# Gate/up products of jobs up to 136 tokens wide, done as two column groups of 64 output rows

## The chip, the cores and the metric

The kernel runs on one core of one Trainium2 chip. The metric is the device time of one execution in microseconds (us), median of several runs. Everything is float32 in and out.

## What is computed

One decoder layer: a causal pooling mixer, a LayerNorm, a sparse expert FFN (top 4 of 32 experts for each of 1024 tokens), a LayerNorm. Nearly all the time goes to the experts:

```python
def expert_ffn(xb, w_gu, b_gu, w_dn, b_dn):      # w_gu: (1024, 2048), w_dn: (1024, 1024) for each expert
    h = xb @ w_gu + b_gu
    g = jnp.minimum(h[..., 0::2], SWIGLU_LIMIT)   # even columns: gate
    up = jnp.clip(h[..., 1::2], -SWIGLU_LIMIT, SWIGLU_LIMIT)   # odd columns: up
    glu = g * jax.nn.sigmoid(SWIGLU_ALPHA * g)
    return ((up + 1.0) * glu) @ w_dn + b_dn

def moe_ffn(x, ...):                              # x: (1024, 1024)
    logits = x @ router_w + router_b
    top_vals, top_idx = lax.top_k(logits, 4)
    gates = softmax(top_vals)
    ...                                           # out[t] = sum over the 4 experts of gates * expert_ffn(x[t])
```

## The kernel before

**Jobs.** After the mixer and the router, which take the first 117 us, the kernel works through jobs. A job is one expert with up to 160 of its tokens. A table computed on the chip orders the jobs by width, and four loops (`WIDTHS`, L603 to L605) run one body each for the widths 160, 144, 136 and 128. In this data 3, 7, 10 and 12 jobs run in them.

**TensorE in a job** (`run_job`, L588). `gate_up` (L527) is called for eight units `u`. A unit is 256 columns of `w_gu`, that is 128 gate and 128 up outputs (`t` = 0 and 1); for each of them eight matmuls (`k`) add into one PSUM bank `ub[r]`, `r` going round four banks. The stationary operand is a 128x128 block of weights `w[:, k, t]`, which is read from the buffer `raw` with a step of two elements (`gate_up_weights`, L306), since gate and up columns alternate; the moving operand is `x_cols[:, k, 0:width]`, the job's tokens. All of it is float32, and the trace shows each such matmul as two pairs of a weight load (LDWEIGHTS, on the row called PEld) and a MATMUL (PE). So a unit is 32 pairs and a job's gate and up products are 256 pairs. After unit 2 come 16 small bf16 matmuls that sort out the next job's tokens (`dispatch`, L504). Then four calls of `down` (L540) with 512 columns moving, 50 pairs in all; between the second and the third, `turn_x` (L514) transposes the next job's tokens. Jobs wider than 128 end in `down_tail` (L557): its matmuls have 32 stationary columns and write to 32 of the PSUM partitions each (`tail_bank[c * TAIL:(c + 1) * TAIL]`), four such column groups in turn, 256 columns moving: 8 pairs of L563 and 64 of L567.

**The other engines.** VectorE waits for each unit (L932), adds the biases and frees the bank (L933), and forms `act`; ScalarE gives the sigmoid (L699) and splits `act` and `w_dn` into two parts for the down products (L705, L711), VectorE the remainders (L912, L918). GpSimd gathers and scatters token rows by indirect DMA (L1053, L1064). SP loads the weights: six loads of 2 MB in a job (`load_weights`, L316), four of `w_gu`, each issued when its two units of the job before are done, and two of `w_dn`, issued when the job before has ended its down products.

Of the kernel before, what the change touches and what calls it, by code (L numbers as in the profile page):

```python
# [32 lines left out]
P = 128  # L33
D = 1024
SEQ = 1024
KD = D // P
# [7 lines left out]
SLOTS = 160  # L44
# [51 lines left out]
def build_program(nc, x, w_mix, mix_scale, ln1, ln2, router_w, router_b, w_gu, w_dn, biases, b_dn, keep,  # L96
# [8 lines left out]
    with ctx:  # L105
        def sb(name, shape, dt=F32):
            return ctx.enter_context(nc.sbuf_tensor(name, shape, dt))
# [10 lines left out]
        x_cols = sb("x_cols", [P, KD, SLOTS])  # L118
# [77 lines left out]
        ub, tb, dispatch_bank, rank_bank = bank[0:4], bank[4:6], bank[6], bank[7]  # L196
# [81 lines left out]
        def out_of(j, u):  # L278

            return j * GU + RING + u + 1  # L280
# [25 lines left out]
        def gate_up_weights(u):  # L306

            return raw[:, u // 2, :, u % 2 * COLS:(u % 2 + 1) * COLS].rearrange("p k (n t) -> p k t n", t=2)
# [93 lines left out]
        def _(pe):  # L402
# [88 lines left out]
            r = rank_bank[:, 0:NT * EXPERTS]  # L491
            pe.matmul(r, tri[:, 0], mask[:, :, :].rearrange("p a b -> p (a b)"), start=True, stop=False)
            for i in range(NT - 1):
                o = rank_bank[:, (i + 1) * EXPERTS:NT * EXPERTS]
                pe.matmul(o, tri[:, 1], mask[:, i:i + 1].to_broadcast((P, NT - 1 - i, EXPERTS)),
                          start=False, stop=i == NT - 2)

            for i in range(NT):
                last = pe.matmul(rank_bank[:, 256:256 + EXPERTS], tri[:, 1], mask[:, i], start=i == 0, stop=i == NT - 1,
                                 skip_group_check=True)  # L500
# [26 lines left out]
            def gate_up(j, u, width):  # L527
                r = u % RING
                pe.wait_ge(s_raw[u // 2], j * 16 + 16)
                pe.wait_ge(s_out_of, out_of(j, u - RING))  # L530
                w = gate_up_weights(u)
                for t in range(2):
                    for k in range(KD):
                        if u == 0 and t == 0 and k % 4 == 0:
                            pe.wait_ge(s_xcol, j * 3 + k // 4 + 2)
                        last = pe.matmul(ub[r][:, t * SLOTS:t * SLOTS + width], w[:, k, t], x_cols[:, k, 0:width],  # L536
                                         start=t == 0 and k == 0, stop=k == KD - 1, skip_group_check=True)
                last.then_inc(s_tile, 1)

            def down(j, n, width):  # L540
# [37 lines left out]
            for n in range(2):  # L578
                last = pe.matmul(rank_bank[0:1, n * P:(n + 1) * P], code[:, n:n + 1], ident, start=True, stop=True)
# [8 lines left out]
            def run_job(j, width):  # L588


                for u in range(GU):
                    gate_up(j, u, width)
                    if u == 2:
                        dispatch(j + 1)
                for n in range(DN):
                    down(j, n, width)
                    if n == 1:
                        pe.wait_ge(s_out_of, out_of(j, GU - 1))
                        turn_x(j + 1)
                if width > P:  # L600
                    down_tail(j)
# [581 lines left out]
```

## Time and profile before

| | us |
|---|---|
| three runs | 1659.94 (1659.88 to 1661.58) |
| the profiled execution | 1658.1 |
| its span, first to last instruction | 1655.8 |
| a job of width 144, from start to start | 48.6 |
| a job of width 136 | 47.3 |
| a job of width 128 | 43.2 |

The profile comes from one execution. Busy time of PE is the union of its matmuls, which overlap: a MATMUL is shown with its whole way through the array (0.28 us for one of 128 columns), while the next starts after 0.11 to 0.14 us. The distance from start to start is therefore what counts, and it is read from a row that merges many equal matmuls (length less one matmul's duration, by the count less one), or from the chain of work that ended last, which gives the merged pieces without overlap. The granted TensorE clock is a share of 2.4 GHz.

### The profile page before, as it was taken

Reading aid. Unit: us, or ns where it says so; the run is one execution under the profiler, and the core shown is the slowest. Engines: PE = TensorE matmul, PEld = TensorE weight load, DVE = VectorE, ACT = ScalarE, POOL = GpSimd, SP = SyncE. Lnnn points to the kernel's source line nnn. Section 1 sums busy time; section 2 is a strip of 40 time slices with the busy share of each in tenths; the row PEclk is TensorE's granted clock in tenths of the full one; section 3 lists DMA queues with packets and bytes.
Section 4 is the critical chain, followed back from the end, with each engine's and each line's share of the span. In section 5 each row is a group of like instructions: output and inputs, shape, how many; then the busy total and the mean of one; then the engine's idle time right before and its main releaser. Section 6 shows DMA issues by size and latency. Waiting matters only on the chain.

```text
span 1655.8 us, 34016 instructions
## 1 busy us (share of the span) xinstructions
PE 1568.6 (95%) x12610; PEld 1450.8 (88%) x12610; DVE 830.9 (50%) x1674; ACT 591.2 (36%) x1044; POOL 370.2 (22%) x588
## 2 busy tenths in 40 slices
PE   6949999999999999999999999999999999999970
PEld 6839998989998899999999999999999999999970
DVE  4655444445544445554444455545555555455546
ACT  3423233333333333333333333334333433343332
POOL 1331110212221121222211212222222222222224
PEclk9979999999999999999999999999999999999995
DMA  9566877789877778988888889889999999999935
GB/s 359 219 238 231 285 257 237 281 284 336 291 271 267 269 283 300 336 300 280 279 281 277 297 301 336 297 281 317 321 319 320 319 319 319 320 318 322 325 85 203
DMA packets 230167, 475.15 MB, mean 287 GB/s; under 512 B 12032, under 2 KB 17520, under 8 KB 230144
## 3 DMA queue, kind: packets, MB, share of 16 engines
q1 hardware_dynamic: 214112, 430.90, 72.2%
q0 software_dynamic: 16032, 43.92, 10.6%
q8 instruction: 17, 0.28, 0.1%
q14 instruction: 6, 0.05, 0.0%
HBM read 439.27 MB, written 35.52 MB: 287 GB/s over the span
## 4 chain that ended last, share of the span: by engine, by line
PE 92%; DVE 3%; DMA 2%; ACT 1%; issue 1%; POOL 1%; SPq 0%; POOLq 0%; DVEq 0%
PE pair L536 60%; PE pair L554 7%; PE pair L553 7%; PE pair L552 7%; PE pair L567 4%; PE pair L524 2%; PE pair L548 1%; PE pair L437 1%; PE pair L510 1%; DVE fin L966 1%; PE pair L563 1%; DMA sum_rows<-y_rows 1%; ACT fin L623 1%; DMA scale_b<-mix_scale 1%; PE pair L519 0%
## 5 line engine op out<-in xcount | busy, mean ns | idle before, releaser
L536 PE MATMUL pair<-x_cols,raw 128*128 128x128 f32 (+3 forms) x8192 | 1004.0, 285 | 0.9 <-ACT x_cols L665 0.9
L536 PEld LDWEIGHTS pair<-x_cols,raw 128*128 128x128 f32 x8192 | 994.0, 196 | 10.3 <-issue 8.2
L932 DVE TENSOR_SCALAR inner<-pair,bias_cur 128x160 f32<-128x160 f32 x256 | 98.2, 384 | 623.9 <-PE pair L536 621.6
L918 DVE TENSOR_TENSOR w_parts<-raw,w_parts 128x2048 fp32r<-128x2048 f32 x128 | 292.7, 2287 | 87.9 <-ACT w_parts L711 87.9
L699 ACT ACTIVATE sig<-inner 128x160 f32<-128x160 f32 x256 | 85.8, 335 | 638.1 <-DVE inner L932 638.0
L711 ACT ACTIVATE w_parts<-raw 128x2048 fp32r<-128x2048 f32 x128 | 244.1, 1907 | 105.7 <-DMA raw<-w_dn 69.4
L552 PE MATMUL pair<-w_parts,act_parts 128*128 128x512 f32 x512 | 202.3, 395 | 0.0
L554 PE MATMUL pair<-w_parts,act_parts 128*128 128x512 f32 x512 | 200.1, 391 | 0.0
L553 PE MATMUL pair<-w_parts,act_parts 128*128 128x512 f32 x512 | 199.7, 390 | 0.0
L1090 POOL CAST select<-kc 128x128 fp32r x32 | 9.3, 289 | 705.9 <-PE pair L567 491.3
L1064 POOL DMA_INDIRECT sum_rows<-y_rows,idx_cur x66 | 105.7, 1601 | 79.4 <-ACT y_rows L678 46.0
L554 PEld LDWEIGHTS pair<-w_parts,act_parts 128*128 128x128 f32 x512 | 96.1, 188 | 20.5
L553 PEld LDWEIGHTS pair<-w_parts,act_parts 128*128 128x128 f32 x512 | 96.3, 188 | 19.7
L552 PEld LDWEIGHTS pair<-w_parts,act_parts 128*128 128x128 f32 x512 | 96.3, 188 | 18.0
L933 DVE TENSOR_SCALAR inner<-pair,bias_cur 128x160 f32<-128x160 f32 x256 | 96.1, 375 | 0.0
L912 DVE TENSOR_TENSOR act_parts<-act,act_parts 128x128 fp32r<-128x128 f32 x256 | 74.9, 293 | 30.0 <-ACT act_parts L705 30.0
L1053 POOL DMA_INDIRECT x_rows<-x_rows,idx_next x66 | 79.5, 1205 | 44.1 <-POOL idx_next L1048 31.7
L936 DVE SCALAR_TENSOR_TENSOR up_gate<-inner 128x160 f32<-128x160 f32 x256 | 83.5, 326 | 8.8
L705 ACT ACTIVATE act_parts<-act 128x128 fp32r<-128x128 f32 x256 | 75.7, 296 | 19.0 <-DVE act L943 19.0
L943 DVE TENSOR_TENSOR act<-up_gate,sig 128x160 f32<-128x160 f32 x256 | 81.7, 319 | 0.0
L1034 POOL COPY idx_cur<-idx_next 128x2 int32<-128x2 int32 x33 | 21.6, 655 | 258.1 <-DMA sum_rows<-y_rows,idx_cur 258.1
L862 DVE TENSOR_TENSOR onehot<-rank_col,kc 128x2048 bf16<-128x2048 f32 x33 | 75.4, 2285 | 0.6 <-POOL rank_col L1014 0.6
(140 smaller groups left out, 934.4 us busy)
## 6 DMA issues: line engine op xcount, KB each, us to landing
raw<-w_gu SPq DMA_DIRECT2D x128, 2048.0 KB, 12.1
raw<-w_dn SPq DMA_DIRECT2D x64, 2048.0 KB, 12.6
x_t<-x SPq DMA_DIRECT2D x8, 512.0 KB, 6.3
x_rows<-x_t SPq DMA_DIRECT2D x8, 512.0 KB, 3.0
sum_rows<-y_rows SPq DMA_DIRECT2D x8, 512.0 KB, 3.4
fin<-sum_rows SPq DMA_DIRECT2D x8, 512.0 KB, 7.6
out<-fin SPq DMA_DIRECT2D x8, 512.0 KB, 2.6
gb<-ln SPq DMA_DIRECT2D x4, 512.0 KB, 11.9
```

The lines of the kernel that those rows point to most:

```text
L536: last = pe.matmul(ub[r][:, t * SLOTS:t * SLOTS + width], w[:, k, t], x_cols[:, k, 0:width], start=t == 0 and k == 0, stop=k == KD - 1, sk ...
L552: pe.matmul(tb[h], act_parts[:, 0, k], hi, start=False, stop=False)
L553: pe.matmul(tb[h], act_parts[:, 0, k], lo, start=False, stop=False)
L554: last = pe.matmul(tb[h], act_parts[:, 1, k], hi, start=False, stop=end)
L699: ac.activation(sig[:, u % 2], inner[:, u % 2, 0], ACT.Sigmoid, scale=SWIGLU).then_inc(s_sig, 1)
L711: ac.activation(w_parts[:, 0, n % PARTS], raw[:, GU // 2 + h, k0:k0 + 4], ACT.Copy).then_inc(s_hi, 1)
L918: ve.tensor_tensor(w_parts[:, 1, n % PARTS], raw[:, GU // 2 + h, k0:k0 + 4], w_parts[:, 0, n % PARTS].bitcast(F32), ALU.subtract).then_inc ...
L932: ve.tensor_scalar(g, gate, bias(u), LIMIT, ALU.add, ALU.min).then_inc(s_in, 1)
L933: ve.tensor_scalar(v, up, bias(KD + u), 1.0 + LIMIT, ALU.add, ALU.min).then_inc(s_out_of, 1)
L936: ve.scalar_tensor_tensor(up_gate[:, u % 2], v, 1.0 - LIMIT, g, ALU.max, ALU.mult).then_inc(s_ug, 1)
L943: ve.tensor_tensor(act[:, u], up_gate[:, u % 2], sig[:, u % 2], ALU.mult).then_inc(s_act, 1)
L1064: po.indirect_dma_start(out=to[:, :], out_offset=bass.IndirectOffsetOnAxis(ap=idx_cur[0:m, part:part + 1], axis=0), in_=y_rows[0:m, part, ...
```

## The change

In `gate_up` each matmul becomes two where the job's width is 136 or less: one with the first 64 of the 128 weight columns, which writes PSUM partitions 0 to 63, and one with the other 64, which writes partitions 64 to 127. Both have the same moving operand. Sums, banks, semaphores and everything else stay. Widths 160 and 144 keep the old form.

```diff
                         if u == 0 and t == 0 and k % 4 == 0:
                             pe.wait_ge(s_xcol, j * 3 + k // 4 + 2)
-                        last = pe.matmul(ub[r][:, t * SLOTS:t * SLOTS + width], w[:, k, t], x_cols[:, k, 0:width],
-                                         start=t == 0 and k == 0, stop=k == KD - 1, skip_group_check=True)
+                        group = 64 if width <= 136 else P
+                        for c in range(0, P, group):
+                            last = pe.matmul(ub[r][c:c + group, t * SLOTS:t * SLOTS + width], w[:, k, t, c:c + group],
+                                             x_cols[:, k, 0:width], start=t == 0 and k == 0, stop=k == KD - 1,
+                                             skip_group_check=True)
                 last.then_inc(s_tile, 1)
```

On TensorE's instruction stream the body of the loop for width 128 reads as follows before, from its head to the first down products (L530 and L542 wait, L506 and L267 belong to `dispatch`; the first dimension of a shape is the number of output partitions):

```order
L604 ISA
L530 ISA
L535 ISA
L536 MATMUL pair<-x_cols,raw 128x128 x4
L535 REGISTER_ALU
L536 MATMUL pair<-x_cols,raw 128x128 x12
L530 REGISTER_ALU
L536 MATMUL pair<-x_cols,raw 128x128 x16
```

and with the change:

```order
L607 ISA
L530 ISA
L535 ISA
L538 MATMUL pair<-x_cols,raw 64x128 x8
L535 REGISTER_ALU
L538 MATMUL pair<-x_cols,raw 64x128 x24
L530 REGISTER_ALU
L538 MATMUL pair<-x_cols,raw 64x128 x32
```

Each unit has 32 matmuls of 64 output partitions in place of 16 of 128, in the same place; nothing changes its order.

The loop for width 136 ends in the tail and then goes round. With the change, TensorE's stream at the end of the 144 loop and the head of the 136 loop is:

```order
L570 MATMUL pair<-raw,act 32x256 x32
L607 REGISTER_ALU
L607 COMPARE_AND_BRANCH
L607 UNCONDITIONAL_BRANCH
L607 ISA
L530 ISA
L535 ISA
L538 MATMUL pair<-x_cols,raw 64x136 x8
```

Here the tail's groups of 32 stand directly before the new groups of 64, where before a 128-wide matmul followed them. The dispatch keeps its place behind unit 2, and so stands between matmuls of the new form:

```order
L538 MATMUL pair<-x_cols,raw 64x136 x32
L506 REGISTER_ALU
L267 REGISTER_ALU
L510 MATMUL pair<-slot_src,onehot 128x6 x16
L530 REGISTER_ALU
L538 MATMUL pair<-x_cols,raw 64x136 x32
```

## Rows read from the trace of the kernel before

**Rows 1.** The page: busy time of the engines, then the chain that ended last.

```profile
PE 1568.6 (95%) x12610; PEld 1450.8 (88%) x12610; DVE 830.9 (50%) x1674; ACT 591.2 (36%) x1044; POOL 370.2 (22%) x588
...
PE pair L536 60%; PE pair L554 7%; PE pair L553 7%; PE pair L552 7%; PE pair L567 4%; PE pair L524 2%; PE pair L548 1%; PE pair L437 1%; PE pair L510 1%; DVE fin L966 1%; PE pair L563 1%; DMA sum_rows<-y_rows 1%; ACT fin L623 1%; DMA scale_b<-mix_scale 1%; PE pair L519 0%
```

**Rows 2.** Groups by line and form: busy us, mean ns of one, idle before.

```profile
L536 PE MATMUL pair<-x_cols,raw 128*128 128x128 f32 x3072 | 366.7, 282 | 0.0
L536 PE MATMUL pair<-x_cols,raw 128*128 128x136 f32 x2560 | 306.8, 282 | 0.0
L536 PEld LDWEIGHTS pair<-x_cols,raw 128*128 128x128 f32 x8192 | 994.0, 196 | 10.3 <-issue 8.2 <-ACT x_cols L665 1.3
L567 PEld LDWEIGHTS pair<-raw,act 128*32 128x32 f32 x1280 | 41.6, 110 | 27.5
```

**Rows 3.** Chain in order of time, one job of width 128: start us, us, what.

```profile
1303.91 11.30 PE pair L536 x96
1315.20 0.38 PE pair L510 x16
1315.59 18.95 PE pair L536 x160
```

**Rows 4.** The same, one job of width 136.

```profile
1005.18 18.96 PE pair L536 x160
```

**Rows 5.** Timeline of PE: start us, us, line, operands, shapes, count.

```profile
58.30 1.11 PE L412 MATMUL pair<-cc,x_t 128*128 128x128 f32 x8
88.79 1.91 PE L458 MATMUL pair<-x_cols,rw 128*32 128x128 f32 x16 [0.17 <-ACT x_cols L635]
420.15 12.04 PE L536 MATMUL pair<-x_cols,raw 128*128 128x144 f32 x96
```

**Rows 6.** Timeline of PE and PEld around the tail of a job of width 144.

```profile
415.58 0.39 PE L553 MATMUL pair<-w_parts,act_parts 128*128 128x512 f32 x1
415.81 0.39 PE L554 MATMUL pair<-w_parts,act_parts 128*128 128x512 f32 x1
416.13 0.42 PE L563 MATMUL pair<-bias_rows,select 128*32 128x256 f32 x4
416.13 0.13 PEld L563 LDWEIGHTS pair<-bias_rows,select 128*32 128x32 f32 x4 [0.35 <-issue]
416.13 0.64 PE L563 MATMUL pair<-bias_rows,select 128*32 128x256 f32 x8
416.58 3.64 PE L567 MATMUL pair<-raw,act 128*32 128x256 f32 x64
419.83 0.39 PE L567 MATMUL pair<-raw,act 128*32 128x256 f32 x3
420.15 0.52 PE L536 MATMUL pair<-x_cols,raw 128*128 128x144 f32 x2
```

**Rows 7.** TensorE's sequencer at the loop's end, same job: ns min/median/max, first and last start.

```profile
L604 PEldq ALU_OP  x1: 32/32/32, 418.8 to 418.8; - x1
```

**Rows 8.** Windows: PE, PEld, DVE, ACT, POOL busy, clock, DMA share, GB/s.

```profile
1303.70:1346.90 43.20, 43.20 (x334) 41.07 (x333) 23.09 (x46) 16.83 (x30) 11.21 (x17) 1.00 0.93 322
1349.90:1385.90 36.00, 36.00 (x290) 34.65 (x290) 23.08 (x46) 13.61 (x25) 9.93 (x16) 1.00 1.05 365
1386.90:1390.90 4.00, 4.00 (x23) 3.46 (x22) 0.00 (x0) 2.83 (x5) 0.29 (x1) 1.00 0.04 14
```

**Rows 9.** Who waited for whom, the whole span: us, times, longest.

```profile
DVE inner L932 <- PE pair L536: 621.6, 194, 13.8
ACT w_parts L711 <- DMA raw<-w_dn: 69.4, 45, 3.0
```

**Rows 10.** DMA queues of the page: packets, MB, share.

```profile
q8 instruction: 17, 0.28, 0.1%
```

## The prediction

> **What bounds the kernel now.** I read the page first: its chain of work that ended last, and the busy shares. TensorE is busy 95% of the span, and the gate and up matmuls of L536 alone are 60% of the chain; DVE, ACT and POOL are at 50, 36 and 22% [rows 1]. Then the groups: no idle time stands before L536 at widths 128 and 136 [rows 2], and it is VectorE that waits for it, 621.6 us in total [rows 9]. So a job lasts as long as TensorE needs for it, and what counts is the distance from one pair (weight load and matmul) to the next.
>
> That distance I took from the chain. At width 128 the 96 pairs ahead of the dispatch take 11.30 us, 117.7 ns each, and the 160 behind it 18.95 us, 118.4 ns each [rows 3]. At width 136 the 160 pairs take 18.96 us, 118.5 ns each [rows 4]. Eight more columns cost nothing, so it isn't the moving data that sets the pace at these widths. At width 144 it does begin to: 96 pairs in 12.04 us, less one of 0.29, is 123.7 ns [rows 5]. What sets 118 ns is the load of 128 columns of weights, read with a step of two. Two rows speak for that. In L458 the load has 32 columns and the moving operand 128: 16 in 1.91 us, less one of 0.27, is 109.1 ns. In L412 the load has 128 columns read in one piece, and the moving operand again 128: 8 in 1.11 us, less one of 0.30, is 116 ns by that row, above the 109.1 [rows 5]. The clock is at its full level (1.00, that is 2.4 GHz) in the stretches of the jobs that I looked at [rows 8], so none of this is the clock.
>
> **The change, step 1: the pair distance.** Each 128-column pair becomes two 64-column pairs, in two column groups. Whether they run beside each other is shown by the tail, which has four groups of 32. Its 64 pairs take 3.64 us; less one of 0.38 and a stagger of 0.02 that is 3.24 us for 15 rounds of four, 216 ns a round [rows 6]. Twice the 109.1 ns of a matmul of 128 columns is 218 ns. So a round of four costs what one matmul of 256 columns would: full concurrency. The loads too: four start within 0.13 less 0.11, that is 0.02 us, and the second round starts about 0.24 us after the first (0.64 less 0.38 against 0.42 less 0.40 us) and not later [rows 6]. If the four loads of 32 columns had followed one another, the last group would have started much later than 20 ns behind the first. I take the two groups of 64 as concurrent in the same way. The load of 64 columns (about half of 118 ns) then hides behind a matmul of 109 ns, and the pace is the moving data's:
>
> - width 128: 109.1 ns (L458) in place of 118.2 (30.25 us over 256). 256 x 109.1 = 27.93 us, against 30.25 us for 11.30 + 18.95: **-2.32 us** a job.
> - width 136: between 109.1 at 128 and 123.7 at 144. The midpoint is 116.4, eight columns at the moving rate (109.1/128 = 0.85 ns a column) on 109.1 give 115.9; I take 116.0. 256 x 116.0 = 29.70 us against 256 x 118.5 = 30.33: **-0.63 us**.
>
> Bounds: no gain at all (the loads of both groups use one path, the rival below), and at most the 109.1 just used, since no float32 matmul of 128 moving columns in this trace is faster.
>
> **Step 2: switching the array between forms.** Around the tail the pairs don't follow at the usual distance. From the last L554 to the first L563 it is 416.13 - 415.81 = 0.32 us, where L553 to L554 is 0.23: 0.09 us lost. From the last L567 group (419.83) to L536 (420.15) it is 0.32 where a round is 0.22: 0.10 us. And the first load of the new form is not hidden: two L536 matmuls from 420.15 on cover 0.52 us, the second starts 0.52 - 0.29 = 0.23 us after the first in place of 0.12, so 0.11 us for a load of 128 columns [rows 6]; the second round of L563 starts 0.24 after the first in place of 0.216, so 0.025 us for one of 32, and I take 0.05 for one of 64. The change makes more of these places. A 128-wide job gets four: from down into gate/up, into the dispatch, back, and into down: 4 x 0.09 = 0.36. Exposed loads: two into gate/up of 0.05, one of some 0.03 into the dispatch (its 16 pairs take 0.38 us), one of 0.11 into down: 0.24. Sum **+0.60 us**. A 136-wide job has the switch out of the tail already, and its exposed load shrinks from 0.11 to 0.05: 3 x 0.09 + 0.05 + 0.03 + 0.11 - 0.06 = **+0.40 us**. Bounds: zero, if only forms of 32 make the array wait; and 0.20 each (0.09 with a whole load of 0.11), 0.80 and 0.60.
>
> The Trainium skill, "TensorEngine Tiling (Array Packing)", section "Tiling Modes", says that a change of the tiling mode drains TensorE. By that rule all four places of a 128-wide job count, and the 0.09 us above would be this drain; the trace shows it for groups of 32 only.
>
> **Step 3: who is late next.** Nothing else is added. VectorE reads the same banks after the same counts. The transfers are the one thing near its limit: in a 128-wide job DMA is busy without a break for about 38 us (share 1.05 in the 36 us shown), and then idle for some 4 us until TensorE has ended the job and releases the `w_dn` loads (share 0.04) [rows 8]. A job that is 1.7 us shorter takes that from the idle stretch, and leaves over 2 us. The `w_dn` loads land no earlier: ScalarE, which waits for them 1.5 us a time now [rows 9], waits some 0.5 us longer in unit 1 and 3; behind it stands the sigmoid of the next unit, and behind that a PSUM bank, which TensorE needs again only four units (14 us) later. I cost this at nothing; if the cover were gone, a job would fall back to its 43.2 us.
>
> **Sum.** Twelve jobs: 12 x (-2.32 + 0.60) = -20.6. Ten jobs: 10 x (-0.63 + 0.40) = -2.3. Together **-22.9 us**. From the profiled execution, 1658.1, that is 1635.2; the median of the runs is 1.8 us above that execution, so **1637 us**, 1.4% faster.
>
> **Rivals.**
>
> *A. The loads don't run side by side (slower).* Place: every pair of L536 at widths 128 and 136, 5632 of them. If two loads of 64 columns share one path, they take at least the 118 ns of the one of 128, and nothing is gained while step 2 is paid: 12 x 0.60 + 10 x 0.40 = +11. If each has a part of its own, more: loads last 196 ns at 128 columns and 110 at 32 [rows 2], 0.896 ns a column, which leaves 118.2 - 114.7 = 3.5 ns of fixed part, paid once more: 5632 x 3.5 = +20. So 1671 to 1691, taken as 1681. It decides from where two loads take longer than 109 ns. For it: these weights are read with a step of two, the tail's are not, and the tail's matmuls last 216 ns, behind which four loads one after another would hide as well. Against it: the first round of the tail above. 9%.
>
> *B. The sequencer can't feed it (slower).* TensorE would take a pair each 54.6 ns, all through a unit, where it now takes one each 118. The tail has 72 pairs in 3.9 us, 54 ns each [rows 6]. At its end the sequencer did the loop's register work at 418.8, while the last tail matmuls started at 419.8 [rows 7]: it was a microsecond, some 20 pairs, ahead, and had not fallen behind. What a longer run does is not shown, nor how far ahead it was when the tail began. If that was 30 pairs, it handed over 42 in the 2.67 us up to 418.8, one in 64 ns; then two take 127 ns and not 118.3, and the cost is 5632 x 8.9 ns = +50 and step 2, +11: 1721. If it was 20 ahead as at the end, it made one in 51 ns, and is no limit. 4%. The Trainium skill, "TensorE: Matmul & The Clock Gate", section "Wait — 56ns, not 53.3ns?", gives about 62 ns for a matmul that the sequencer decodes in microcode; an estimate by that figure is 1703 (124 ns for two).
>
> *C. Instructions are fetched again at each turn.* 17 blocks of 16 KB were fetched in the span [rows 10], for 32 jobs, so today a loop's body stays in place from turn to turn. The bodies for 136 and 128 grow from some 840 and 690 instructions of TensorE to some 1350 and 1200. If they no longer fit, each turn waits for a block, about 1 us, which a 136-wide job can't hide: 10 to 20 us of the gain go, 1647 to 1657. The Trainium skill, "Runtime: NRT & Kernel Launch", section "Instruction fetch mechanics", gives TensorE 2048 instructions in blocks of 256 and a fetch where a branch's target is not there; by those figures, an estimate, both bodies still fit. 8%.
>
> *D. The transfers or ScalarE's wait come through,* and half of the gain goes: 1648. 8%.
>
> *E. The change doesn't do what it says:* the load of a column group waits for the matmuls of its rows, and each distance is a load and a matmul, 59 + 109 ns: 5632 x 50 ns = +280, 1940. The 109.1 ns of L458 and the 216 ns of the tail, whose loads and matmuls all use the same 128 rows, are against it. 1%. The Trainium skill, the page on TensorE named in B, section "Part 3: Packing small matmuls — row/col tiling", has such a rule: a load overlaps running matmuls only where its row group differs. The trace disagrees already before the change.
>
> **How the numbers follow.** The forecast has 70%: with step 2 at zero it gives 1626, with step 2 at its upper bounds and 116.4 at width 136 it gives 1642, and I put little below 1629. C and D reach to 1657, most of them below 1652. The range 1629 to 1652 holds the forecast (67 of its 70) and most of C and D (13 of 16), 8 in 10; A, B and E (14%) lie above. A measurement of this kernel tells a change from none at about 0.2%, 3.3 us. Faster: 84% (forecast, and nearly all of C and D); same: 2%; slower: 14% (A, B, E).
>
> **What would show it.** In the profile of the changed kernel the merged L538 rows of width 128 should have 320 matmuls behind the dispatch in about 17.5 us (54.6 ns each, in twos), and of width 136 in 18.6 us. Jobs of 128 should be 41.4 us apart and those of 136 some 47.1, those of 144 still 48.6. Distances of 0.3 us between the last down matmul and the first L538 show step 2. A second load that starts only when the first has ended shows A; loads busy without a break at about 62 ns a pair show B; more than 17 instruction blocks show C; idle time of PE before L538 that ends with a DMA, or with a VectorE copy, shows D. The forecast is wrong where the pair distance at width 128 isn't near 109 ns for two.

## The result, and the profile after

The change took the kernel from 1659.91 us (median of 4 runs, 1658.56 to 1661.58) to 1637.03 us (median of 4, 1636.83 to 1637.45). The ratio is 0.9862, 95% interval 0.985 to 0.9875: 1.4% faster. Forecast were 1637 us and a range of 1629 to 1652.

The first lines of the page after, to be held against [rows 1] and, for the instructions, [rows 10]:

```profile
span 1635.1 us, 45280 instructions
...
PE 1549.1 (95%) x18242; PEld 1419.4 (87%) x18242; DVE 828.6 (51%) x1674; ACT 589.2 (36%) x1044; POOL 365.8 (22%) x588
...
q8 instruction: 21, 0.34, 0.1%
...
PE pair L538 59%; PE pair L557 7%; PE pair L555 7%; PE pair L556 7%; PE pair L570 4%; PE pair L524 2%; PE pair L437 1%; PE pair L551 1%; PE pair L510 1%; DVE fin L969 1%; PE pair L566 1%; PE pair L412 1%; PE pair L458 1%; ACT fin L626 1%; DMA scale_b<-mix_scale 1%
```

TensorE has 5632 pairs more and is busy 19.5 us less. It is still the bound. Four blocks of instructions more were fetched (21 in place of 17). The two longer loop bodies have 512 instructions each more, which is 256 for each of the four blocks; nothing is fetched a second time.

The groups by line and form, to be held against [rows 2]:

```profile
L538 PEld LDWEIGHTS pair<-x_cols,raw 128*64 128x64 f32 x11264 | 631.0, 138 | 8.9 <-issue 8.4
L538 PE MATMUL pair<-x_cols,raw 128*64 128x128 f32 x6144 | 340.7, 273 | 0.0
...
L538 PE MATMUL pair<-x_cols,raw 128*64 128x136 f32 x5120 | 301.0, 279 | 0.0
...
L538 PE MATMUL pair<-x_cols,raw 128*128 128x144 f32 x1792 | 223.2, 287 | 0.0
```

At width 128 the busy time fell from 366.7 to 340.7 us, at width 136 from 306.8 to 301.0. A load of 64 columns lasts 138 ns, where one of 128 had 196 and one of 32 had 110.

One job of width 128 in the timeline of PE (the down matmuls left out), the first two and the last L538 row being the starts of this job and the next:

```profile
1295.24 0.39 PE L557 MATMUL pair<-w_parts,act_parts 128*128 128x512 f32 x1
1295.56 10.70 PE L538 MATMUL pair<-x_cols,raw 128*64 128x128 f32 x192
1306.20 0.56 PE L510 MATMUL pair<-slot_src,onehot 128*128 128x6 bf16 x16
1306.68 17.69 PE L538 MATMUL pair<-x_cols,raw 128*64 128x128 f32 x320
1324.30 0.50 PE L551 MATMUL pair<-bias_rows,select 128*128 128x512 f32 x1
...
1336.99 0.44 PE L538 MATMUL pair<-x_cols,raw 128*64 128x128 f32 x4
```

From 1295.56 to 1336.99 is 41.43 us, where a job of 128 had 43.15. 192 pairs in 10.70 us, less one of 0.27, are 54.6 ns each, 109.2 for two: the 109.1 ns that was taken from L458 in [rows 5]. From the last L557 to the first L538 it is 0.32 us, as at the tail in [rows 6], where it was 0.23 before.

And one of width 136, held against [rows 4]:

```profile
946.70 11.34 PE L538 MATMUL pair<-x_cols,raw 128*64 128x136 f32 x192
957.98 0.56 PE L510 MATMUL pair<-slot_src,onehot 128*128 128x6 bf16 x16
958.47 18.76 PE L538 MATMUL pair<-x_cols,raw 128*64 128x136 f32 x320
...
993.92 0.46 PE L538 MATMUL pair<-x_cols,raw 128*64 128x136 f32 x4
```

320 pairs in 18.76 us, less one of 0.28, are 57.9 ns each, 115.9 for two. From start to start the job takes 47.22 us in place of 47.34.

The windows over a 128-wide job, in the same columns as [rows 8]:

```profile
1295.50:1336.90 41.40, 41.40 (x589) 38.74 (x588) 22.96 (x46) 16.72 (x30) 10.02 (x17) 1.00 0.96 336
1341.50:1375.50 34.00, 34.00 (x498) 32.09 (x495) 22.28 (x44) 13.06 (x25) 8.13 (x15) 1.00 1.05 365
1376.90:1378.90 2.00, 2.00 (x15) 1.45 (x16) 0.00 (x0) 1.69 (x3) 0.24 (x1) 1.00 0.05 16
```

The transfers are busy for 38 us as before, and their idle stretch at the job's end has shrunk from 4 us to about 2. The shorter job took its time from there.

The whole difference adds up: twelve jobs of 128 by 1.73 us (43.15 less 41.43, before rounding) are 20.7 us, ten of 136 by 0.12 us are 1.2, together 21.9 us. The medians differ by 22.9 us, and the spans of the two profiles by 20.7: in these two the first job starts at 117.0 us before and at 118.5 after. That start lies between 117 and 121 us in the profiles of all these kernels, whatever they change, so a difference of 1 us either way says nothing about the jobs.

### The profile page after: what moved, and what is told of

Its sections match the earlier page's. It is cut to its first block, busy times and chain, and to the rows that moved or that the text cites. A ratio compares the mean times of both kernels' runs of the same rounds, so it can differ in the third digit from the quotient of the medians.

```text
span 1635.1 us, 45280 instructions
## 1 busy us (share of the span) xinstructions
PE 1549.1 (95%) x18242; PEld 1419.4 (87%) x18242; DVE 828.6 (51%) x1674; ACT 589.2 (36%) x1044; POOL 365.8 (22%) x588
## 4 chain that ended last, share of the span: by engine, by line
PE 93%; DVE 2%; DMA 1%; ACT 1%; POOL 1%; issue 1%; SPq 0%; POOLq 0%; DVEq 0%
PE pair L538 59%; PE pair L557 7%; PE pair L555 7%; PE pair L556 7%; PE pair L570 4%; PE pair L524 2%; PE pair L437 1%; PE pair L551 1%; PE pair L510 1%; DVE fin L969 1%; PE pair L566 1%; PE pair L412 1%; PE pair L458 1%; ACT fin L626 1%; DMA scale_b<-mix_scale 1%
## 5 line engine op out<-in xcount | busy, mean ns | idle before, releaser
L538 PE MATMUL pair<-x_cols,raw 128*64 128x128 f32 (+3 forms) x13824 | 972.4, 279 | 0.9 <-ACT x_cols L668 0.9
L538 PEld LDWEIGHTS pair<-x_cols,raw 128*64 128x64 f32 (+1 forms) x13824 | 957.6, 149 | 13.9 <-issue 12.1
L714 ACT ACTIVATE w_parts<-raw 128x2048 fp32r<-128x2048 f32 x128 | 244.1, 1907 | 122.1 <-DMA raw<-w_dn 83.5
L557 PE MATMUL pair<-w_parts,act_parts 128*128 128x512 f32 x512 | 200.2, 391 | 0.0
L557 PEld LDWEIGHTS pair<-w_parts,act_parts 128*128 128x128 f32 x512 | 96.1, 188 | 20.9
L1056 POOL DMA_INDIRECT x_rows<-x_rows,idx_next x66 | 89.8, 1360 | 44.1 <-POOL idx_next L1051 30.7
L939 DVE SCALAR_TENSOR_TENSOR up_gate<-inner 128x160 f32<-128x160 f32 x256 | 83.5, 326 | 8.8
L1037 POOL COPY idx_cur<-idx_next 128x2 int32<-128x2 int32 x33 | 16.7, 507 | 254.3 <-DMA sum_rows<-y_rows,idx_cur 254.3
```

Of the source, the lines that this page charges most:

```text
L538: last = pe.matmul(ub[r][c:c + group, t * SLOTS:t * SLOTS + width], w[:, k, t, c:c + group], x_cols[:, k, 0:width], start=t == 0 and k == ...
L557: last = pe.matmul(tb[h], act_parts[:, 1, k], hi, start=False, stop=end)
L714: ac.activation(w_parts[:, 0, n % PARTS], raw[:, GU // 2 + h, k0:k0 + 4], ACT.Copy).then_inc(s_hi, 1)
L939: ve.scalar_tensor_tensor(up_gate[:, u % 2], v, 1.0 - LIMIT, g, ALU.max, ALU.mult).then_inc(s_ug, 1)
L1056: po.indirect_dma_start(out=x_rows[0:m, part, 0:n], out_offset=None, in_=src[:, :], in_offset=bass.IndirectOffsetOnAxis(ap=idx_next[0:m, p ...
```

## The experiments

All ratios are to the kernel before, run on the same chip.

| run | median us | ratio, 95% interval |
|---|---|---|
| the change | 1637.03 | 0.9862 (0.985 to 0.9875) |
| groups at width 128 only | 1639.68 | 0.9882 (0.9865 to 0.9898) |
| groups at all widths | 1641.96 | 0.9892 (0.9876 to 0.9909) |
| no groups, neighbouring weights | 1634.69 | 0.9854 (0.9837 to 0.987) |
| groups, neighbouring weights | 1637.15 | 0.987 (0.9853 to 0.9886) |
| 16 pairs of one group in a row | 2014.77 | 1.2143 (1.2124 to 1.2161) |
| 8 pairs in a row | 1742.68 | 1.0498 (1.0482 to 1.0514) |
| dispatch in groups too | 1635.00 | 0.9852 (0.9837 to 0.9867) |
| groups of 32 | 2006.52 | 1.2086 (1.2054 to 1.2117) |
| groups of 32 in units 5 to 7 | 1746.89 | 1.0531 (1.0514 to 1.0547) |
| groups and width 112 | 1618.42 | 0.975 (0.9736 to 0.9763) |
| no groups, width 112 | 1660.26 | 1.0004 (0.9995 to 1.0013) |
| groups, dispatch too, widths 120 and 112 | 1611.98 | 0.9717 (0.9704 to 0.973) |

My theory was: at widths 128 and 136 the load of 128 weight columns sets the pace, two groups load side by side and leave the pace to the moving data, and each change of the array's form costs about a tenth of a microsecond and a load that nothing hides. The rivals were that loads share a path, that something else in the overlap gave the gain, that the sequencer or the fetch of instructions limits, and that the transfers take over.

### Which widths gain

```diff
-                        group = 64 if width <= 136 else P
+                        group = 64 if width <= P else P
```

> The new form for width 128 only; width 136 is as before. My theory (a width of 128 gains 9 ns a pair, a width of 136 only 2 ns, which three switches of the array nearly eat): the ten jobs of 136 go back from 47.22 to 47.34 us, so 1.2 us is lost and the time is 1638.2 us. Rival (136 contributes its -2.3 us in full and something else was lost elsewhere): 1639.3 us or more. Second rival (136 costs more at its borders than it gains): 1636 us or less.

Measured: 1639.68 us; the jobs of 136 take 47.34 us again, those of 128 stay at 41.43. So the ten jobs of 136 contribute 1.2 us, as the theory has it. The medians can't tell 1.2 us from 2.3 by themselves: 1639.68 is nearer to the rival's 1639.3 than to the 1638.2 of the theory, but the intervals overlap. The distances of the jobs can, and they are those of the theory.

```diff
-                        group = 64 if width <= 136 else P
+                        group = 64
```

> The new form at all widths, 144 and 160 too. My theory (two groups only help where the load of 128 weight columns, 118 ns, is longer than the moving data takes): at 144 and 160 the pair distance stays at 123 and 136 ns, the switches cost some 0.3 us a job more, ten jobs: +3 to +4 us against the change, 1640.5 us. Rival (two groups also shorten what is above the moving data's own time, or the gain was in the overlap at the unit's ends): a job of 144 gets shorter than 48.59 us and the time falls below 1636 us.

Measured: 1641.96 us. The group of width 144 in that trace:

```profile
L538 PE MATMUL pair<-x_cols,raw 128*64 128x144 f32 x3584 | 222.7, 286 | 0.0
```

222.7 us, where the undivided matmuls have 223.2: nothing to gain. A job of 144 takes 48.93 us in place of 48.59. No pair gets shorter, so 0.34 us is the price of its three more switches (into the dispatch, back, into down), less the little that is saved behind the tail. The theory holds, and the price of a switch with what it exposes is about 0.11 us.

### Is it the load, and why 118 ns

The kernel before, and the change, with weights in one piece. Both versions leave out the separation of gate and up columns, so their outputs are not the layer's; they are for timing alone.

```diff
-            return raw[:, u // 2, :, u % 2 * COLS:(u % 2 + 1) * COLS].rearrange("p k (n t) -> p k t n", t=2)
+            return raw[:, u // 2, :, u % 2 * COLS:(u % 2 + 1) * COLS].rearrange("p k (t n) -> p k t n", t=2)
```

> The kernel before (no column groups), but the weights of a matmul are 128 neighbouring columns and not every second one, so gate and up get each other's columns; counts, sizes and order stay. My theory (the step of two makes the load slower, 118 ns against the 112 ns of a load in one piece, and the load sets the pace at 128 and 136): 128 falls to 112 ns, 1.6 us a job, 136 to 116 ns, 0.6 us a job: 1660 - 19 - 6 = 1635 us. Rival (118 ns is a fixed distance of pairs that has nothing to do with how the weights are read): 1660 us.

> The change, with weights of neighbouring columns as in the run before. My theory (behind the matmul of a group its load of 64 columns is hidden, however it is read): pair distances as in the change, 110 and 116.5 ns for two, 1637 us. Rival (the load still sets the pace with two groups): the time falls by some 5 us or more with the faster load.

Measured: 1634.69 and 1637.15 us. The groups of the first:

```profile
L536 PE MATMUL pair<-x_cols,raw 128*128 128x128 f32 x3072 | 348.0, 275 | 0.0
L536 PE MATMUL pair<-x_cols,raw 128*128 128x136 f32 x2560 | 301.7, 280 | 0.0
L536 PEld LDWEIGHTS pair<-x_cols,raw 128*128 128x128 f32 x8192 | 970.5, 191 | 10.4 <-issue 8.2 <-ACT x_cols L665 1.3
```

Without any groups 366.7 us become 348.0 and 306.8 become 301.7, by the way the weights are read alone: the distance at 128 is 112 ns from start to start, and a load lasts 191 ns in place of the 196 of [rows 2]. So it was the load that set the pace, and the step of two costs it 6 ns. With groups the same edit changes next to nothing (340.7 and 300.9 us): the load is hidden, however it is read. A job of 128 takes 41.56 us with neighbouring weights and no groups, 41.44 with both; a job of 136 takes 46.85 and 47.17, so there the groups cost more than they give once the load is faster. The change gets around a slow load; a faster load would have given the same.

The same cause seen from the other side, with a fifth loop for the six experts that have at most 112 tokens, added to the kernel before and to the change:

```diff
-WIDTHS = (SLOTS, 144, 136, P)
+WIDTHS = (SLOTS, 144, 136, P, 112)
...
-                last.then_inc(s_down, 2 if n == DN - 1 and width == P else 1)
+                last.then_inc(s_down, 2 if n == DN - 1 and width <= P else 1)
```

> The kernel before (no column groups) with the fifth loop of width 112. My theory (the load of 128 columns sets 118 ns, however few columns move): jobs of width 112 take 43.15 us like those of 128, and the time is 1660 us. Rival (the gain of the narrow loop has nothing to do with the groups): those jobs fall to about 40 us, 1640 us.

> The change with a fifth loop of width 112 for the six experts with up to 112 tokens. In groups of 64 the moving data sets the pace, so a pair distance of 96 to 97 ns for two is due, 3.4 us a job less. If TensorE stays the bound: 6 x -3.4 = -20, 1617 us. My theory (the transfers, busy for 38 us of each job of 41.4, and the w_dn loads that start only at a job's end, take over at about 39.5 us a job): 6 x -1.9 = -11, about 1626 us, with idle time of TensorE that ends with a transfer or with what waits for one. Rival (a further loop costs more than it gives): 1637 us or more.

Measured: 1660.26 us without groups, 1618.42 with them. Without groups the moving columns don't count at all, six jobs by form:

```profile
L536 PE MATMUL pair<-x_cols,raw 128*128 128x128 f32 x1536 | 183.4, 282 | 0.0
L536 PE MATMUL pair<-x_cols,raw 128*128 128x112 f32 x1536 | 183.1, 281 | 0.0
```

and with groups:

```profile
L538 PE MATMUL pair<-x_cols,raw 128*64 128x128 f32 x3072 | 170.4, 273 | 0.0
L538 PE MATMUL pair<-x_cols,raw 128*64 128x112 f32 x3072 | 150.6, 260 | 0.1
```

This is the most direct evidence: one edit is worth nothing before the change and 18.6 us after it. My expectation that the transfers would hold such jobs at 39.5 us was wrong, though. They take 38.01 us, what TensorE needs, with the DMA share at 1.05 throughout:

```profile
1446.00:1484.00 38.00, 38.00 (x590) 35.37 (x589) 22.88 (x47) 16.30 (x32) 9.63 (x17) 1.00 1.05 365
```

Only the first two give something back (39.03 and 39.52 us). In the second, TensorE waits for the gathered rows of the next job. Who waited for whom in that run, and the place in the timeline:

```profile
PE pair L519 <- DMA x_rows<-x_rows,idx_next: 3.2, 2, 2.2
```

```profile
1409.65 0.41 PE L519 MATMUL pair<-kc,x_rows 128*128 128x128 f32 x2 [0.98 <-DMA x_rows<-x_rows,idx_next]
```

The 2.2 us stand ahead of the first job, the 0.98 us in the second job of 112. The first job of 112 doesn't wait there. Its gate and up products behind the dispatch take 0.8 us longer than in the jobs that follow, while four instruction blocks are fetched (1346 to 1365 us); no row names a wait for an engine or a transfer, so that the fetch makes the loss is likely and not shown.

So in jobs of 38 us the transfers have nothing left, and in the change's 41.4 us they were not the limit.

### How near the two groups must stand

The group as the outer loop, eight k of one and then eight of the other, and the same in runs of four k. A k is two pairs, so these are runs of 16 and of 8 pairs. The diffs show the loops alone; the wait for `x_cols` stays with the first group:

```diff
                 for t in range(2):
-                    for k in range(KD):
-                        for c in range(0, P, group):
+                    for c in range(0, P, group):
+                        for k in range(KD):
```

```diff
                 for t in range(2):
-                    for k in range(KD):
-                        for c in range(0, P, group):
+                    for k0 in range(0, KD, 4):
+                        for c in range(0, P, group):
+                            for k in range(k0, k0 + 4):
```

> The change with the group as the outer loop: all eight k of the first 64 columns, then all eight of the other 64. My theory (the array starts matmuls of another group before earlier ones of a busy group, but only as far as instructions have been handed to it; the sequencer was seen about 16 to 20 pairs ahead): the groups can still overlap in part, since a group's run is 16 pairs, so the distance for two lies between 110 and 218 ns; at the edge of the window I expect 130 to 200 ns: 5632 x 20 to 90 ns, 1750 to 2140 us. Rival (each group has a queue of its own that runs freely): 1637 us. Rival (only neighbours run side by side): the groups follow each other, 218 ns: about 2245 us.

> The change with four k of the first group, then four of the second (8 pairs in a row for one group, where the run with the group outermost had 16 and overlapped some 6 of 16). My theory (matmuls overtake a busy group only within what has been handed to the array, 16 to 20 pairs): a run of 8 fits in this window, and the distance for two stays near 110 ns, 1637 to 1660 us. Rival (the window is only some 6 pairs): 6 of 8 overlap, the rest does not: 5632 x 25 ns, 1780 us.

Measured: 2014.77 and 1742.68 us. The rows of width 128 in the first and in the second:

```profile
L538 PE MATMUL pair<-x_cols,raw 128*64 128x128 f32 x6144 | 541.4, 276 | 0.0
```

```profile
L539 PE MATMUL pair<-x_cols,raw 128*64 128x128 f32 x6144 | 398.1, 280 | 0.0
```

In place of 340.7 us. In jobs: 58.17 and 46.22 us, in place of 41.43. In the change 32 pairs, 16 of each group, take 16 x 109.1 ns = 1.75 us. With runs of 16 a job has this stretch 16 times and is 16.74 us longer, so two runs of 16 took 1.75 + 16.74/16 = 2.79 us, 12.8 times 109.1 ns for each run. With runs of 8, 4.79 us spread over 32 stretches of 0.873 us give 1.02 us for two runs, 4.7 times 109.1 ns for each. Both are 3.2 to 3.3 less than the run is long. The trace bears it out: inside a run of 16 the matmuls start about 109 ns apart, and at each change of group seven of them start within 0.33 us. So at each change of group about three pairs overlap, and no more. The time with runs of 16 lies in the wide range that I expected; that with runs of 8, expected at 1637 to 1660 us, does not. My window of 16 to 20 pairs was wrong: however many the sequencer had handed over, only about three of them ran beside the other group. The same products in another order cost 106 us in runs of 8 and 378 in runs of 16. The change's order, with the groups innermost and two pairs each, is part of what makes it work; what exactly bounds the overlap at three I didn't isolate.

### The switches

The dispatch's matmuls of widths 128 and 136 in two groups too:

```diff
                     for i in range(NT):
-                        last = pe.matmul(dispatch_bank[0:m, 8 * part:8 * part + 6], onehot[:, i, part * P:part * P + m],
-                                         slot_src[:, i], start=i == 0, stop=i == NT - 1)
+                        for c in range(0, m, group):
+                            last = pe.matmul(dispatch_bank[c:c + group, 8 * part:8 * part + 6],
+                                             onehot[:, i, part * P + c:part * P + c + group],
+                                             slot_src[:, i], start=i == 0, stop=i == NT - 1)
...
-                        dispatch(j + 1)
+                        dispatch(j + 1, 64 if width <= 136 else P)
```

> The change with the dispatch's matmuls (L510) of widths 128 and 136 in two groups of 64 too, so that the array keeps its form from the first unit to the down products. Two switches a job go, 0.16 us. Theory 1 (the array waits at each change of form): if the dispatch keeps its 25 ns a step, 22 x 0.16 = -3.5 us, 1633.5 us. Theory 2 (the bf16 loads of 128 columns are fast and those of 64 in a group are not, 16 steps at 50 ns or more against 25): +0.4 us, net +0.25 us a job, 1642 us. I expect theory 2.

Measured: 1635.00 us; jobs of 128 take 41.32 us (0.11 less), those of 136 47.09 (0.13 less). The place in the timeline:

```profile
1302.74 1.59 PE L540 MATMUL pair<-x_cols,raw 128*64 128x128 f32 x26
1304.16 0.65 PE L511 MATMUL pair<-slot_src,onehot 128*64 128x6 bf16 x32
1304.66 3.59 PE L540 MATMUL pair<-x_cols,raw 128*64 128x128 f32 x62
```

Theory 2, which I had preferred, fell, but theory 1 isn't quite right either. 32 pairs last 0.65 us where 16 undivided ones last 0.56. Less one matmul of 0.17 us that is (0.65 - 0.17)/15 = 32 ns for two, not the 25 ns that an undivided one takes (and not 50). So the dispatch itself got 0.09 us longer, the two switches that went with what they expose were worth some 0.20 us, and 0.11 to 0.13 us are left of the expected 0.16. The sum over 22 jobs is 2.5 us, small against the intervals of the medians but the same in every job.

### Sequencer and fetch

Groups of 32, first everywhere at widths 128 and 136, then in three units only:

```diff
-                        group = 64 if width <= 136 else P
+                        group = 32 if width <= 136 else P
```

```diff
-                        group = 64 if width <= 136 else P
+                        group = (32 if u >= 5 else 64) if width <= 136 else P
```

> Four groups of 32 in place of two of 64 at widths 128 and 136. The data's pace stays 109 and 116 ns, now for four pairs, so the sequencer must hand over a pair in 27 ns, and the bodies grow to some 2200 and 2400 instructions. If neither limits, 1637 us. If instructions are handed over at no more than one pair in 51 to 54 ns (the tail's rate), 5632 x 95 ns: 2170 us. If a pair takes 30 ns, +60 us. If only the fetch of instructions at each turn shows (more than 25 blocks in the queue row), some us a job: 1640 to 1700 us. I expect one of the last two.

> The change, with groups of 32 in units 5 to 7 only (384 pairs of a job), so that the bodies stay at some 1730 and 1580 instructions. It separates the two causes that the run with groups of 32 throughout mixed. Theory 1 (there the fetch of instructions cost it all; a pair can be handed over in 27 ns): a job of 128 stays within 0.3 us of 41.43, 1640 us, and the queue row shows about 24 blocks. Theory 2 (the sequencer needs 31 ns a pair, what is left of 43 ns when the idle time is taken off): +1.4 us a job, 1670 us. Theory 3 (43 ns a pair whatever the fetch does): +6 us a job, 1770 us.

Measured: 2006.52 and 1746.89 us; none of the times that I had expected came. In the first, every turn of the loops for 136 and 128 fetches instructions again. The queue's row, who waited for whom, and the loop's branch (ns min/median/max):

```profile
q8 instruction: 249, 4.08, 0.8%
```

```profile
PE pair L538 <- issue: 273.3, 137, 3.9
...
L607 PEldq COMPARE_BRANCH  x32: 76/3332/3907, 170.9 to 1949.4; - x32
```

The second separates the causes better than I had planned, since it came out differently in the two widths. Jobs of 128 take 41.55 to 41.63 us from the second on, nearly what the change has, and their groups of 32 run like this:

```profile
1587.79 9.25 PE L538 MATMUL pair<-x_cols,raw 128*32 128x128 f32 x332
```

The row holds the last 332 of the 384 pairs of units 5 to 7. That is 27.1 ns a pair, a quarter of 109: the sequencer keeps up with twice the change's rate, and the rival B is out for good. Jobs of 136 take 55 to 58 us. A stretch that is nearly one of them, its instruction queue in the same stretch, and the whole run's:

```profile
900.00:957.00 57.00, 49.97 (x840) 45.03 (x836) 23.14 (x46) 16.73 (x30) 9.92 (x17) 0.94 0.72 246
```

```profile
q8 instruction: 9, 0.15, 1.1%
```

```profile
q8 instruction: 105, 1.72, 0.4%
```

Nine blocks in one job, and TensorE idle for 7 of 57 us. The job that starts at 905.04 takes 58.0 us, 10.8 more than the 47.22 of the change, so waiting isn't all of it. Its idle places, and two windows behind the last of them (the column behind the busy times is the clock):

```profile
905.04 12.68 PE L538 MATMUL pair<-x_cols,raw 128*64 128x136 f32 x192 [3.23 <-issue]
...
931.37 3.91 PE L538 MATMUL pair<-x_cols,raw 128*32 128x136 f32 x127 [1.53 <-issue]
937.56 5.57 PE L538 MATMUL pair<-x_cols,raw 128*32 128x136 f32 x124 [2.28 <-issue]
```

```profile
937.60:939.60 2.00, 2.00 (x53) 2.00 (x56) 1.42 (x1) 0.00 (x0) 0.00 (x0) 0.73 0.17 55
939.60:942.60 3.00, 3.00 (x71) 3.00 (x65) 0.00 (x0) 0.00 (x0) 0.00 (x0) 0.61 0.00 0
```

TensorE was idle twice within a few us, and then its granted clock stood at the lower level (1.2 GHz) for part of these windows, though it was busy again: 0.73 and 0.61 of full speed. Over the 57 us the mean is 0.94, and 0.06 of 57 is 3.4 us. So two thirds of what this job loses is waiting for instructions, and one third is the clock that fell after it.

The body of 128 has 780 pairs and some 20 other instructions there, about 1580 in all; the body of 136 has 852 pairs, about 1730. The first stays in place from turn to turn, the second doesn't. In the change they have 1200 and 1340. So rival C was not far: with 240 to 390 instructions more in the body of 136, the change would have been a loss.

### The fastest version

Dispatch in groups, and loops of 120 and 112 (with the edit to the dispatch above, and the edit to `s_down` of the width of 112):

```diff
-WIDTHS = (SLOTS, 144, 136, P)
+WIDTHS = (SLOTS, 144, 136, P, 120, 112)
```

> The version that should be fastest: groups of 64 in gate/up and dispatch at widths to 136, and loops of width 120 and 112. Against the run with width 112: four jobs of 120 at about 39.7 us in place of 41.4 (-6.8) and 22 jobs 0.12 us shorter (-2.6): 1609 us if TensorE stays the bound. If the transfers, at share 1.05 throughout the jobs of 112, are the limit for a longer row of short jobs, TensorE waits for the gathered rows: 1612 to 1620 us.

Measured: 1611.98 us, ratio 0.9717. Jobs of 120 take 39.61 us and those of 112 37.95, but for two of 38.90 and 38.93. It is faster than the change, and 2.8% faster than the kernel before. It lies between the two expectations; 2 us of the 3 that are missing are those two jobs.

## Why the prediction was right, and where it was not

**What bounds.** Right, and shown: the load of 128 weight columns set 118 ns at widths of 136 and less. A width of 112 without groups changes nothing, and weights without the step of two speed the kernel up by as much as the change does.

**Step 1, the pair distance.** 109.1 ns forecast and 109.2 measured at width 128; 116.0 and 115.9 at width 136. The tail's rounds of four had told rightly that matmuls and loads of column groups run side by side. I had taken that over without asking for how long a run of one group it holds: about three pairs. The change stays below it with its runs of two.

**Step 2, the switches, and the sum per job.** A job of 128: -1.72 us forecast, -1.73 measured. Part of this is luck, since two terms were off by about 0.1 us each and cancelled. The load behind the dispatch was not hidden in the kernel before either. The first pairs behind it, before and after:

```profile
1315.45 0.48 PE L536 MATMUL pair<-x_cols,raw 128*128 128x128 f32 x2
```

```profile
1306.68 0.44 PE L538 MATMUL pair<-x_cols,raw 128*64 128x128 f32 x4
```

Before, the second pair starts 0.48 - 0.28 = 0.20 us after the first in place of 0.12, so 0.08 us were exposed; after, the second round starts 0.16 us after the first in place of 0.11, so 0.05 are. The 118.2 ns that stood for the old pace had this load inside. Without it they are 117.9, and the pairs gained 2.2 us and not 2.32. The switches cost 0.5 us and not 0.60: from start to start, the way into gate/up costs 0.15 us more than before (0.14 forecast), the way into the dispatch 0.11 (0.12), the way back 0.04 (0.14: the first start comes 0.07 later and the load exposes 0.03 less), and the way into down 0.20 (0.20).

A job of 136: -0.23 forecast (-0.63 and +0.40), -0.12 measured, which is the step that missed, by half of its small sum. The places have the same sizes there, and behind the tail 0.06 is saved, as credited. Two things failed. The 118.5 ns that stood for the old pace are 18.96 us by 160 with an exposed load of 0.09 inside; without it they are 117.9, and 256 of the 0.6 ns were counted as gain where one exposed load goes, some 0.06 us too much. And the twelve product matmuls of the first down call take 2.55 us from the first start to the last in a 136-wide job, in place of 2.50: they follow each other after 231 to 240 ns and not 227. Jobs of 128 show such stretches in both kernels; what makes them I didn't find out.

The Trainium skill, "TensorEngine Tiling (Array Packing)", section "Tiling Modes", says that a change of the tiling mode drains the array. The trace after agrees for groups of 64 as well, with 0.32 us in place of 0.23 from the last down matmul to the first gate/up one.

**Step 3, who is late next.** Right for this change: the transfers' idle stretch shrank from 4 to 2 us and hid it, and PE has no idle time before L538 at these widths. ScalarE's waits for `w_dn` grew from 69.4 [rows 9] to 83.5 us and reached nobody. But the limit of about 39.5 us a job, which I named ahead of the run with width 112, was too high: jobs of 38.0 us run without a wait.

```profile
ACT w_parts L714 <- DMA raw<-w_dn: 83.5, 44, 4.5
```

**The sum.** 22.9 us forecast, 21.9 by the jobs and 22.9 by the medians. The agreement of the medians to 0.1 us is partly luck; the ten jobs of 136 were off by 1.1 us, and the runs vary by as much.

**The rivals.** A (shared load path) is excluded by the 109.2 ns. B (sequencer) by 27.1 ns a pair. C (fetch) is real and was nearer than the 8% suggest. It didn't decide here, but its price was too low: I had one block and about 1 us a turn, and the body of 1730 instructions took nine blocks and about 10 us. The Trainium skill, "Runtime: NRT & Kernel Launch", section "Instruction fetch mechanics", gives 2048 instructions for TensorE. Here a body of about 1730 was already fetched again and one of about 1580 was not, so for the loops of this kernel the measurement sets the limit between the two. D (transfers) is near at jobs of 38 us, where the transfers are busy throughout, and not at 41.4. E is excluded by the 109.2 ns too. The Trainium skill, "TensorE: Matmul & The Clock Gate", section "Part 3: Packing small matmuls — row/col tiling", says that a load overlaps running matmuls only in another row group. The trace disagrees: all loads use all 128 rows, and in each column group a load of 138 ns and a matmul start every 109 ns.

## What to carry to other kernels

Read the distance from start to start at two sizes of the moving operand. Where it doesn't fall with the size, as here from 136 to 112 columns, the weight load sets the pace, and splitting the columns into two groups of 64, issued in turn, hides it. From 144 columns on the split gave nothing here and cost about 0.1 us at each change of form. Where the layout of the weights can be chosen, reading them in one piece gave as much here. Once the load is hidden, narrower moving operands pay that didn't before, which together with the dispatch was worth more here (25 us) than the split itself (23 us). Count the instructions of a loop's body before doubling its matmuls: between 1580 and 1730 on TensorE this kernel went from 0.2 us to 10 us a turn.

## What was not expected of the hardware

- About three pairs overlap where the stream changes from one column group to another, whether the runs are 8 or 16 pairs long (1.02 and 2.79 us for two runs).
- Bf16 matmuls of 6 moving columns with 64 stationary columns in two groups ran at 32 ns for two, where one of 128 columns takes 25 ns.
- A float32 load of 128 weight columns, read with a step of two, sets a distance of 118 ns, and read in one piece one of 112.
- With a body of about 1730 instructions a job of width 136 took 57 us in place of 47.2, with nine instruction blocks fetched; with a body of 1580 a job of 128 took 41.6 us in place of 41.4, with none. A third of the 10 us was the clock, which fell to 1.2 GHz after the waits.
